# Unsplit fp32 products of the first output slab, an earlier sixth slab load, and a group norm root on 67 elements a partition

## The edit

- The first output slab is not split any more: its eight products (four row blocks by two halves of the columns) are fp32 matmuls of the unrounded attention output `mix_at` with the slab as loaded. Three of them stand where the idle products stood; five stand around the group norm. ScalarE's and VectorE's work of splitting the slab, and of making a high and a low half of the attention output, is gone.
- Two of the second wave's products move to banks 0 and 1, since banks 4 and 5 now hold the output projection's sums.
- Slab 5 (the sixth) is loaded right after slab 4, at the end of the last wave, without waiting for slab 0 to be used; its place in the ring was free.
- In the group norm the sum of squares of each head is written once for each head (67 elements on each used partition) and not to all 64 channels of it; root and reciprocal run on that, and a further product on TensorE spreads the inverse to the channels.

```diff
@@ -239,8 +239,6 @@
         late_low = sb(low, "late_low", [P, SLAB], F32R)
     raw_late = sb(r1c, "raw_late", [P, SLAB])
     with ExitStack() as low:
-        first_high = sb(low, "first_high", [P, SLAB], F32R)
-    with ExitStack() as low:
         last_low = sb(low, "last_low", [P, SLAB], F32R)
     raw_last = sb(r1c, "raw_last", [P, SLAB])
     r1c.close()
@@ -268,12 +266,9 @@
         rlow_hi = sb(early, "rlow_hi", [P, XC], F32R)
         low_up_hi = sb(early, "low_up_hi", [P, AW], F32R)
-    for dt in (F32R, F32):
-        with ExitStack() as early:
-            sb(early, f"before_{dt.name}", [P, 4 * CC * XC])
-            first_slab = sb(early, f"first_{dt.name}", [P, SLAB], dt)
-        if dt == F32R:
-            first_low = first_slab
+    with ExitStack() as early:
+        sb(early, "before_slab", [P, 4 * CC * XC])
+        first_slab = sb(early, "first_slab", [P, SLAB])
     r2c = ExitStack()
     xo = sb(r2c, "xo", [NR, D])
     z = sb(r2c, "z", [NC, D])
@@ -298,8 +293,9 @@
     qtok = sb(rq, "qtok", [NJ, 2 * AW + GL])
     rq.close()
     rqm = ExitStack()
-    mix_hi = sb(rqm, "mix_hi", [P, KT, NC], F32R)
-    mix_lo = sb(rqm, "mix_lo", [P, KT, NC], F32R)
+    mix_at = sb(rqm, "mix_at", [P, CC, NC])
+    mix_hi = sb(rqm, "mix_hi", [P, CC, NC], F32R)
+    mix_lo = sb(rqm, "mix_lo", [P, CC, NC], F32R)
     rqm.close()
     sb(perm, "room3", [P, 2 * AW + GL])
     qfm = sb(perm, "qfm", [P, CC, NJ])
@@ -577,6 +572,12 @@
         return 4 + (i + 2 * (n % 2)) % 3
+    def u_bank(w):
+        return (5, 0)[w]
+
+    def wt_bank(w):
+        return (4, 1)[w]
+
     def spread_bank(c):
         return 6 if c % 2 == 0 else 4
@@ -650,9 +651,6 @@
         def slab(l):
             n = slab_size(l)
-            if l == RING:
-
-                sp.wait_ge(slab_used, 1)
             if l > RING:
                 sp.wait_ge(slab_used, l - RING + 1)
@@ -663,6 +661,7 @@
         sp.wait_ge(xt_ready, 2 * STEPS)
         slab(RAW + 1)
+        slab(RING)
         sp.wait_ge(state_ready, NB)
         sp.wait_ge(y_ready, 1)
@@ -672,7 +671,7 @@
         sp.dma_start(cstate[:, :, :], a["cstate"]).then_inc(xo_landed, 16)
         for p in range(2):
             sp.dma_start(a["wkv_out"][rows(p)], s0[rows(p), :, rows(p)]).then_inc(outs, 16)
-        for l in range(RING, L_FF + 6):
+        for l in range(RING + 1, L_FF + 6):
             slab(l)
         sp.wait_ge(ln_done, 2)
         for k, n in enumerate(("ln2_g", "ln2_b")):
@@ -920,9 +919,9 @@
         def att_mix():
             ac.wait_ge(a_pv, H)
-            ac.activation(mix_hi[:, 0:CC, 0:OT], banks[:, 7, 0:CC * OT].rearrange("p (c t) -> p c t", c=CC), ACT.Copy)\
-                .then_inc(amix_hi, 1)
-            own(amix_hi)
+            ac.activation(mix_at[:, :, 0:OT], banks[:, 7, 0:CC * OT].rearrange("p (c t) -> p c t", c=CC), ACT.Copy)\
+                .then_inc(amix_ready, 1)
+            own(amix_ready)
         def sample_exp():
             ac.wait_ge(s_max, 1)
@@ -980,10 +979,10 @@
             ac.wait_ge(u0_ps, 2 * w + 1)
             if w:
                 ac.wait_ge(s_ps, 2 * w)
-            ac.activation(nu[:, :], banks[:, 5, :], ACT.Copy, scale=-1.0).then_inc(nu_ready, 1)
+            ac.activation(nu[:, :], banks[:, u_bank(w), :], ACT.Copy, scale=-1.0).then_inc(nu_ready, 1)
             ac.wait_ge(nu_ready, 2 * w + 1)
             ac.wait_ge(wt_ps, w + 1)
-            ac.activation(wt[:, w, :], banks[:, 4, :], ACT.Copy).then_inc(wt_ready, 1)
+            ac.activation(wt[:, w, :], banks[:, wt_bank(w), :], ACT.Copy).then_inc(wt_ready, 1)
             own(wt_ready)
             if w:
                 root_table()
@@ -1004,15 +1003,6 @@
                 att_exp(i)
             if i == H + 1:
                 att_mix()
-            if i in (STEPS - 2, STEPS - 1):
-
-
-                wait_landed(ac, 0)
-                ac.wait_ge(state_ready, 2)
-                for q in range(2):
-                    x = slice(SLAB // 4 * (2 * (i % 2) + q), SLAB // 4 * (2 * (i % 2) + q + 1))
-                    ins = ac.activation(slab_high_half(0)[:, x], slab_raw(0)[:, x], ACT.Copy)
-                ins.then_inc(slab_hi, 1)
         for w in range(NB // 2):
             for n in (2 * w, 2 * w + 1):
@@ -1044,12 +1034,11 @@
         ac.wait_ge(u0_ps, NB)
         slab_high(1)
-        ac.wait_ge(gnc_ps, 1)
+        ac.wait_ge(gn_ps, 1)
         ac.activation(gtmp, banks[:, 7, 0:CC * NC].rearrange("p (c t) -> p c t", c=CC), ACT.Square).then_inc(gn_sq, 1)
         own(gn_sq)
-        ac.wait_ge(gnv_ps, 1)
-        ac.activation(gtmp, banks[:, 0, 0:CC * NC].rearrange("p (c t) -> p c t", c=CC), ACT.Sqrt, bias=col("eps", 1),
-                      scale=1.0 / HD).then_inc(gn_root, 1)
+        ac.wait_ge(gn_ps, 2)
+        ac.activation(gsd, banks[:, 0, 0:NC], ACT.Sqrt, bias=col("eps", 1), scale=1.0 / HD).then_inc(gn_root, 1)
         own(gn_root)
         def norm(i):
@@ -1313,12 +1302,6 @@
             ve.tensor_scalar(probs[:, h % 2, :], probs[:, h % 2, :], inv, None, ALU.mult).then_inc(a_norm, 1)
             own(a_norm)
-        def att_low():
-            ve.wait_ge(amix_hi, 1)
-            tt(mix_lo[:, 0:CC, 0:OT], banks[:, 7, 0:CC * OT].rearrange("p (c t) -> p c t", c=CC),
-               mix_hi[:, 0:CC, 0:OT].bitcast(F32), ALU.subtract).then_inc(amix_lo, 1)
-            own(amix_lo)
-
         def sample_score():
             ve.wait_ge(s_prod, 1)
             ve.tensor_reduce(sscore[:, :], kv[:, :, :].rearrange("p t (h d) -> p (t h) d", d=HD), AX, ALU.add)\
@@ -1477,13 +1454,6 @@
             own(scr_ready)
             own(scr_ready)
-        def first_low_half(k):
-
-            x = slice(SLAB // 2 * k, SLAB // 2 * (k + 1))
-            ve.wait_ge(slab_hi, k + 1)
-            tt(slab_low_half(0)[:, x], slab_raw(0)[:, x], slab_high_half(0)[:, x].bitcast(F32), ALU.subtract)\
-                .then_inc(slab_lo, 1)
-
         def beside_halving(i):
             if i < H:
                 soft(i)
@@ -1505,7 +1475,6 @@
                 sample_heads()
             if i == 6:
                 old_state(0)
-                sample_low()
             if i == 7:
                 chain_s(0)
             if i == 8:
@@ -1539,8 +1507,6 @@
                 beside_halving(i)
                 doubling(w, l)
                 beside_doubling(i)
-        first_low_half(0)
-        first_low_half(1)
         chain_s(NB - 2)
         old_state(NB - 1)
         chain_u(NB - 1)
@@ -1551,19 +1517,20 @@
         chain_s(NB - 1)
         def slab_low(l):
             n = split_size(l)
-            ve.wait_ge(slab_hi, l + 2)
+            ve.wait_ge(slab_hi, l)
             tt(slab_low_half(l)[:, 0:n], slab_raw(l)[:, 0:n], slab_high_half(l)[:, 0:n].bitcast(F32), ALU.subtract)\
                 .then_inc(slab_lo, 1)
         ve.wait_ge(gn_sq, 1)
         link(tt(yy[:, :, :], gg[:, :, :], banks[:, 7, 0:CC * NC].rearrange("p (c t) -> p c t", c=CC), ALU.mult))
         ve.wait_ge(gn_root, 1)
-        link(ve.reciprocal(gtmp, gtmp))
-        link(tt(yy[:, :, :], yy[:, :, :], gtmp, ALU.mult))
+        ve.reciprocal(gsd, gsd).then_inc(gn_inverse, 1)
+        ve.wait_ge(gn_ps, 3)
+        link(tt(yy[:, :, :], yy[:, :, :], banks[:, 0:CC, NC:2 * NC], ALU.mult))
         link(tt(yy[:, :, :], yy[:, :, :], vown[:, :, :], ALU.add))
-        ve.tensor_copy(mix_hi[:, CC:KT, :], yy[:, :, :]).then_inc(mixb_ready, 1)
+        ve.tensor_copy(mix_hi[:, :, :], yy[:, :, :]).then_inc(mixb_ready, 1)
         own(mixb_ready)
-        tt(mix_lo[:, CC:KT, :], yy[:, :, :], mix_hi[:, CC:KT, :].bitcast(F32), ALU.subtract).then_inc(mixb_ready, 1)
+        tt(mix_lo[:, :, :], yy[:, :, :], mix_hi[:, :, :].bitcast(F32), ALU.subtract).then_inc(mixb_ready, 1)
         slab_low(1)
         def norm(i, res):
@@ -2027,7 +1994,7 @@
             pe.wait_ge(nu_ready, n + 1)
             if n == 0:
-                pe.wait_ge(smix_lo, 1)
+                pe.wait_ge(smix_ready, 1)
             if n == 2:
                 pe.wait_ge(rhs_ready, 1)
             for c in range(CC):
@@ -2056,22 +2023,27 @@
                     ins = mm(banks[:, b, hs], xf[:, 2 * (n % 2) + g, quarter(i)], nu0[n // 2][:, n % 2, hs])
                 ins.then_inc(u0_ps, 1)
-            u_block(2 * w, 5)
+            u_block(2 * w, u_bank(w))
             pe.wait_ge(xt_ready, 2 * (NLEV - 1) * (w + 1))
             pe.wait_ge(x_ready, 14 * (w + 1))
             for h in range(H):
                 i, g = divmod(h, 2)
                 c, p, hs = head(h)
-                ins = mm(banks[p, 4, quarter(c)], kktok[:, hs], xf[:, 2 + g, quarter(i)])
+                ins = mm(banks[p, wt_bank(w), quarter(c)], kktok[:, hs], xf[:, 2 + g, quarter(i)])
             ins.then_inc(wt_ps, 1)
             if w:
-                pe.wait_ge(amix_lo, 1)
+                pe.wait_ge(amix_ready, 1)
                 chain_s(2 * w)
             else:
                 pe.wait_ge(nu_ready, 1)
             u_block(2 * w + 1, 5 + 2 * w)
+
+        def whole_out(k, m):
+
```

(88 more changed lines are left out.)

## The computation

```python
def rwkv7_time_mix(...):
    ...
    S_T, ys = lax.scan(step, wkv0.astype(f32), xs)
    y = jnp.swapaxes(ys, 0, 1)
    mu = jnp.mean(y, -1, keepdims=True)
    yc = y - mu
    y = yc * lax.rsqrt(jnp.mean(yc * yc, -1, keepdims=True) + GN_EPS)
    y = y.reshape(B, T, RWKV_WIDTH) * gn_w + gn_b
    bonus = jnp.sum(r * k * r_k, -1, keepdims=True) * v
    y = (y + bonus.reshape(B, T, RWKV_WIDTH)) * g
    return y, S_T

def token_mixer(...):
    ...
    mixed = jnp.concatenate([att.reshape(B, T, ATT_WIDTH).astype(jnp.float32), y_rw], axis=-1)
    return mixed.astype(x.dtype) @ w_out, k, v, wkv_T.astype(x.dtype)

def decoder_layer(...):
    ...
    x1 = layer_norm(ALPHA * x + h, ln1_g, ln1_b)
    f, conv_T = conv_ffn(x1, conv_prev, w_ffn_in, conv_w, conv_b, w_ffn_out)
    y = layer_norm(ALPHA * x1 + f, ln2_g, ln2_b)
```

## The kernel as it stood

| | |
|---|---|
| median of three runs | 407.22 us (406.54 to 416.5) |
| profiled execution, its own time | 405.26 us |
| its span on the slowest core | 402.6 us |
| spans of the eight cores | 397.9 to 402.6 us |
| TensorE matmul busy | 379.7 us, 94% |
| VectorE busy | 290.8 us, 72% |
| ScalarE busy | 200.7 us, 50% |
| chain that ended last | TensorE 71%, VectorE 11%, ScalarE 8%, DMA 7% |

### Profiler output for the unedited kernel

One profiled execution on the slowest core, in us unless ns is written; L12 is line 12 of the kernel. 1 busy time (PEld: TensorE's weight loads), 2 busy tenths in 40 slices (PEclk: granted clock), 3 DMA queues, 4 the chain that ended last, 5 costly groups with the idle time before them and its releaser, 6 DMA issues.

```text
span 402.6 us, 9102 instructions; the slowest of 8 cores (397.9 to 402.6 us)
## 1 busy us (share of the span) xinstructions
PE 379.7 (94%) x3906; PEld 296.9 (74%) x3906; DVE 290.8 (72%) x480; ACT 200.7 (50%) x261; POOL 15.2 (4%) x13
## 2 busy tenths in 40 slices
PE   7899999999999998899999999899999999999993
PEld 2799999999999987677689778688545555556550
DVE  1666973798975263798656577857889998989934
ACT  3567554346355335433534421547457667586801
POOL 0000000000000311000000000000200000000400
PEclk9999999999999999999999999989999999999998
DMA  7764243352130051010000005997868999999400
GB/s 195 274 243 141 90 155 103 118 178 93 50 104 2 28 149 30 15 30 17 15 15 2 2 17 168 322 343 254 277 216 257 324 340 345 343 335 343 185 0 26
DMA packets 11140, 61.88 MB, mean 154 GB/s; under 512 B 2774, under 2 KB 3186, under 8 KB 8156
## 3 DMA queue, kind: packets, MB, share of 16 engines
q1 hardware_dynamic: 11100, 61.31, 45.7%
HBM read 60.46 MB, written 0.85 MB: 152 GB/s over the span
## 4 chain that ended last, share of the span: by engine, by line
PE 71%; DVE 11%; ACT 8%; DMA 7%; issue 2%; SPq 0%; ACTq 0%; DVEq 0%
PE banks L1669 67%; DMA raw<-in_late 3%; DMA x_raw<-in_x 3%; DVE slab_lows L1127 2%; ACT s_hi L1041 2%; ACT xx L961 2%; PE banks L1921 1%; DMA w_raw<-in_w 1%; DVE last_low L1127 1%; DVE late_low L1127 1%; PE banks L1976 1%; PE banks L1882 1%; ACT hu L1058 1%; DVE conv L1130 1%; DVE own_lo L1127 1%
## 5 line engine op out<-in xcount | busy, mean ns | idle before, releaser
L1669 PE MATMUL banks<-x_lo,w_hi 128*128 128x258 f32 x272 | 76.7, 284 | 1.6 <-DVE x_lo L1127 1.6
L1669 PE MATMUL banks<-x_hi,w_hi 128*128 128x258 f32 x272 | 76.4, 288 | 1.5 <-ACT x_hi L818 1.5
L1669 PE MATMUL banks<-x_hi,w_lo 128*128 128x258 f32 x272 | 76.5, 283 | 0.0
L1669 PEld LDWEIGHTS banks<-x_hi,w_hi 128*128 128x128 f32 x272 | 50.5, 189 | 4.1 <-issue 3.1
L1669 PEld LDWEIGHTS banks<-x_lo,w_hi 128*128 128x128 f32 x272 | 51.4, 189 | 2.5 <-DVE x_lo L1127 1.7
L1669 PEld LDWEIGHTS banks<-x_hi,w_lo 128*128 128x128 f32 x272 | 51.3, 189 | 0.0
L1127 DVE TENSOR_TENSOR slab_lows<-raw,s_hi 128x3072 fp32r<-128x3072 f32 (+1 forms) x11 | 41.1, 3742 | 2.1 <-ACT s_hi L1041 2.1
L1041 ACT ACTIVATE s_hi<-raw 128x3072 fp32r<-128x3072 f32 (+1 forms) x11 | 33.8, 3082 | 3.0 <-DMA raw<-in_late 2.8
L727 ACT ACTIVATE w_hi<-w_raw 128x1024 fp32r<-128x1024 f32 x17 | 18.0, 1061 | 32.9 <-DMA w_raw<-in_w 32.9
L1127 DVE TENSOR_TENSOR pp<-banks,cst 128x512 f32<-128x512 f32 x28 | 17.8, 685 | 15.6 <-PE banks L1669 15.4
L1127 DVE TENSOR_TENSOR w_lo<-w_raw,w_hi 128x1024 fp32r<-128x1024 f32 x17 | 20.8, 1225 | 11.5 <-ACT w_hi L727 11.1
(11 more groups left out here) (348 smaller groups left out, 767.5 us busy)
## 6 DMA issues: line engine op xcount, KB each, us to landing
raw<-in_late SPq DMA_DIRECT2D x11, 2048.0 KB, 13.5
w_raw<-in_w SPq DMA_DIRECT2D x17, 512.0 KB, 3.7
raw_late<-in_late SPq DMA_DIRECT2D x3, 2048.0 KB, 13.0
raw_last<-in_late SPq DMA_DIRECT2D x3, 2048.0 KB, 13.5
own_raw<-in_w_qr SPq DMA_DIRECT2D x3, 1024.0 KB, 6.0
x_raw<-in_x SPq DMA_DIRECT2D x4, 516.0 KB, 10.0
first_float<-in_late SPq DMA_DIRECT2D x1, 2048.0 KB, 10.9
abias<-in_abias SPq DMA_DIRECT2D x8, 132.0 KB
```

The lines of the kernel that those rows point to most:

```text
L1669: return pe.matmul(out, l, r, start=start, stop=stop)
```

## Measured

New time over old: 1.0101, so slower.

The changed kernel takes 409.94 us (median of 6 runs, 409.26 to 410.74) beside 406.67 us for the kernel before, runs on the same chip. The ratio is 1.0101, with a 95% interval of 1.0072 to 1.013: slower by about 1% (the medians are 3.3 us apart). The forecast was 407.3 us with a range from 405.2 to 409.2.

What follows compares the result with a forecast made beforehand. TensorE was taken to bound the kernel where the change acts. Costs of 0.7 to 1.2 us against gains of 0.6 to 0.7 made it 0.1 to 0.5 us slower: 407.3 us, range 405.2 to 409.2.

Steps and rivals of the forecast that it cites:

- the early slab changes nothing: Sixth slab's early load: next load still waits for a used slab, TensorE runs without pause from 300 to 370 us; no effect.
- strongest way to a slower kernel: Unsplit products prolong the low clock through the wave's end and delay the norm's loads behind the sixth slab: 3 to 4 us, 411 us.
- a longer low clock in the wave: Last solver wave: unsplit products prolong the low clock through its end; part of a case of 3 to 4 us, 411 us.
- The wave: Last halving: two unsplit products replacing five idle ones cost 0.6 to 1.1 us before the doubling, a third 0.2 after it.
- The low clock that the prediction read in this place: Last halving: granted clock averages 0.89 over 15 us, about 3.3 us at 1.2 GHz, so the idle products ran at low level.
- The group norm: Second slab's low half starts about 0.5 us earlier, TensorE reaches the new start at about the same time; gain 0.4 to 0.5.
- Root and reciprocal: Group norm on 67 elements: together they save about 1.4 us, the reciprocal falling from 1.83 to an estimated 0.6.
- the spreading of the inverse with its handover: Group norm: spreading the inverse costs eight more TensorE records and a handover, about 0.9 us.
- two small subtractions: Two small subtractions that go from VectorE give perhaps 0.2 us.
- The sum: Whole kernel: +0.7 to +1.2 and -0.6 to -0.7 us, so 0.1 to 0.5 us slower; within 2% at chance 0.95.

## Review

### Why the prediction was wrong

**The main cause.** The kernel became slower because the sixth slab's load, issued early, stands in front of the small loads of the same queue. The residual rows and the convolution state then landed 10.6 and 11.2 us after their issue instead of 3.2 and 5.0 (on the slowest core of each kernel's profile; over all cores 8.8 to 12.8 us instead of 3.2 to 6.1). The residual addition waits for both; with the slab late again its second half comes 11.6 us behind the group norm's centring product, in the changed kernel 13.4 to 16.5 us, so 1.8 to 4.8 us later, by core. With only this load put back to its old place, and all the rest of the change left in, the kernel took 406.27 us, a ratio of 1.0007 to the kernel before (0.9975 to 1.004), where the whole change has 1.0101 (1.0072 to 1.013). With only the first megabyte of the slab early it took 407.81 us, a ratio of 1.0064 (1.0024 to 1.0103).

The Trainium skill, in "DMA: Bandwidth & Descriptors", section "Queues, rings and completion order", says that on each DMA engine the descriptors of a ring are consumed in ring order. The trace agrees in its outcome: 22 KB issued at 281.17 us landed at 292.4, after the 2 MB that had been issued at 268.38 in front of them and landed at 289.5.

**The step that failed: the early slab changes nothing.** In its sum the prediction asked only who waits for the slab itself, found nobody, and priced its early load at zero. That much was right: after the early load the DMA stood nearly idle (share 0.01 from 298 to 306 us on core 1). What was left out is what the load pushes back. The trace of the kernel before had what was needed: the fifth slab, issued at 268.1 us, took 12.1 us to land, so to about 280.2, just when the small loads were issued at 279.7; two more megabytes at some 340 GB/s, the rate there in stretches with the DMA busy throughout, are another 6.2 us by estimate. The addition that needs the small loads began at 289.9 us, nine to ten microseconds after their issue, and the longest landing had been 5.3. The load spends that slack and more: the residual rows took 7.4 us longer than before and the convolution state 6.2.

**A wait of the kernel's own making.** The addition reads only the residual rows, but it waits for a semaphore (`xo_landed`) that both loads raise, so also for the convolution state, which landed 2 us behind them on core 1 (292.4 and 290.35 us). No run tried them apart.

**The other side was named, with the wrong weight.** The prediction gave the delay of the norm's loads behind the sixth slab as one half of its strongest way to a slower kernel, at 3 to 4 us and 411 us. That half came true, and the kernel took 409.94 us; the other half, a longer low clock in the wave, did not. The case was priced outside the range, which ended at 409.2.

**The clock behind the late addition was not in the sum.** The late addition leaves TensorE idle, for 3.56 us on core 1, once its four idle products have run. On six of eight cores the stretch from the transposes to the first feed-forward copy then took 1.35 to 2.6 us longer than the 7.36 us of the kernel before, and the granted clock of core 1 in the stretch behind the pause averaged 0.79. With seven idle products instead of four behind the output projection, seven of eight cores had 7.14 to 7.37 us there although the wait stayed, 3.0 us and more on each core; only the core that waited 5.46 us had 8.80. In total that kernel took 408.85 us, a ratio of 1.0087 (1.0049 to 1.0125), which is not apart from the changed kernel's; the mean span of its eight cores, though, was 403.1 us on average against 404.4. So the clock's loss in that stretch is shown, about 1.3 to 1.5 of the 3.8 us on the average core, and its share in the time of the slowest core is not settled. The Trainium skill, "TensorE: Matmul & The Clock Gate", Part 1 on the clock gate, says that an array without work falls back to half its rate. The trace agrees for the four longest pauses, 3.56 to 5.07 us, all of which cost clock; of the four of about 2 us, two did and two did not.

**The wave: right in kind, at the low end.** The prediction put 0.6 to 1.1 us for the two unsplit products in place of the five idle ones, and 0.2 for the third one, which is 0.8 to 1.3 (it carried 0.7 to 1.2 into its sum). At the full clock the stretch from the first of them to the centring product went from 14.03 to 14.72 us, +0.69. The low clock that the prediction read in this place was no rule of it: in the kernel before, one of eight cores had it from these products on (15.59 us) and one just before them, and in the changed kernel one core had it (16.36 us).

**The group norm: right in kind, too small in size.** Forecast was 0.4 to 0.5 us. The low half starts 1.13 us earlier, and the residual addition could start 1.13 us earlier (10.8 against 11.9 us behind the centring product, with the load put back). Root and reciprocal saved the 1.4 us that the prediction gave them. The term mis-sized is the spreading of the inverse with its handover, estimated at 0.9 us: the eight records hold TensorE 0.45 us, and the next VectorE step starts 0.58 us behind the end of the reciprocal, 0.55 more than before. The narrower sum of squares, left out of the estimate, saved another 0.25 (0.33 us on TensorE where the wide one took 0.62). With the group norm changed alone on the kernel before, nothing was gained: the addition stayed 11.91 us behind the centring product, since TensorE still had the split slab's products to do. So the unsplit slab is what lets the norm's gain through. The 0.2 us that the prediction gave for two small subtractions gone from VectorE no run shows apart.

**The sum.** On a core, +0.69 and -1.13 give -0.44 us, then the late loads add 1.8 to 4.8 us and the clock 0 to 2.6. Without the early load no change would have been left, as the run with it put back shows; the total missed for a part priced at zero. That run's 0.44 us is not visible in its interval of 0.3% to either side; the mean span of its eight cores, 400.0 us beside 400.6, goes the same way.

### What to carry to other kernels

Price an early load by what is issued behind it on the same queue, and not only by who waits for its own data: read the landing times of the small transfers, when their users start, and add the new bytes at the rate of a busy queue. If a place in a ring comes free early, issue the small, soon-needed loads first, or the big one in their wake. Two changes may need each other: shortening VectorE's chain won nothing until TensorE's work in the same stretch had been cut too.

### What the runs showed of the hardware

- A 22 KB transfer issued 13 us behind two slabs of 2 MB took 9.7 to 12.8 us to land over the eight cores, against 4.9 to 6.1 us where only one slab had been issued 13 us before.
- The granted clock fell after pauses of TensorE that differed little between cores: core 0 paused 2.15 us before the transposes and then took 8.85 us to the first copy; core 6 paused 2.27 us and took 7.37. The length of the pause alone does not tell whether the clock falls.
- Four products of a 128x32 weight with 67 columns, eight records, held TensorE for 0.33 us, less than one product of a 128x128 weight with 268 columns (0.62 us).
